# A hybrid attention and recurrence layer on eight cores: early weight loads on another queue, and the output weights, key rotation, root and norm factor moved

## The edit

It has seven parts. (1) The eight loads of early w_x columns leave SP's queue. ACT issues slab 0 before `par`, slabs 1 and 2 after it, and slab k+3 right behind its activation of slab k, for k from 0 to 4. (2) PE makes slab 0's third product before slab 1, and the first six products of `x_late(2)` before `spread_rstd`. (3) `own_gates` is cut at 3, 5 and 6 in place of 2, 4 and 5; after slice 3 it signals `g_half_done`, at which SP issues the first half of `w_out` (the recurrence's rows, now in the front half of the buffer); the other half waits for `g_ready` as before. (4) POOL rotates the late keys before it scales the latents; `output_lo(0)` stands before the products `yr`. (5) `half_rstd` leaves `gate_rinv` and is multiplied into the inverse root of attention's norm on POOL (`gated_rstd`); the reciprocal is taken at every fourth T. (6) Decays of tile 3 stand on ACT before the copies of the stacks; scan 0 stands behind `latT_l`, and the scan of tile 3 is cut in two halves, after S 3 and T 2. (7) SSR moves from group 1 to group 2; ACT's gate tanh, squares of states and copies of w_out stand at other steps.

```diff
         steps += [("R", 0) if last else ("S", 2 * g + 2)]
...
-        if g == 1:
+        if g == 2:
             steps += [("SSR",)]
...
         for k in range(KD):
-            load(wx_raw[:, k, EARLY], a["w_x"][k][:, EARLY], wx_in[k])
...
-        sync.wait_ge(g_ready, 1)
         for i, half in enumerate((slice(NC, 2 * NC), slice(0, NC))):
-            load(w_out[:, half, :], a["w_out"][half].rearrange("k p n -> p k n"), wout_in[i])
+            sync.wait_ge(g_ready if i else g_half_done, 1)
+            load(w_out[:, NC * i:NC * i + NC, :], a["w_out"][half].rearrange("k p n -> p k n"), wout_in[i])
...
-                if k >= 1:
-                    pe.wait_ge(h_lo, k + 1)
+                if k != 1:
+                    behind = max(k - 1, 0)
+                    pe.wait_ge(h_lo, behind + 2)
                     for c in tiles:
-                        mm = x_pass(k - 1, c, 2 * c, 1, (0, 1), False, k == KD)
+                        mm = x_pass(behind, c, 2 * c, 1, (0, 1), False, k == KD)
...
+                if k == KD // 2 - 1:
+                    mm.then_inc(g_half_done, 1)
...
-            pe.wait_ge(gT_copied, 1)
+            pe.wait_ge(ymT_lo, 1)
...
         x_early()
+        x_late(2, range(0, 1))
         spread_rstd()
-        x_late(2)
+        x_late(2, range(1, KD))
...
-        own_gates(0, 2)
+        own_gates(0, 3)
         transpose_latents()
-        own_gates(2, 4)
+        own_gates(3, 5)
         transpose_query_stack()
         transpose_key_stack()
-        own_gates(4, 5)
+        own_gates(5, 6)
...
+        def load_early_weights(k):
+            act.dma_start(wx_raw[:, k, EARLY], a["w_x"][k][:, EARLY]).then_inc(wx_in[k], 16)
+
...
+        load_early_weights(0)
         act.dma_start(par[:, :], a["par"]).then_inc(par_in, 16)
+        load_early_weights(1)
+        load_early_weights(2)
...
         for k in range(KD):
             input_hi(k)
+            if k + 3 < KD:
+                load_early_weights(k + 3)
             square_slab(k)
...
+        decays(3)
         act.wait_ge(qstT_ready, 1)
...
-        decays(3)
...
-        hi_after = {("T", 3): 0, ("T", 4): 1, ("T", 5): 2, ("T", 6): 3}
-        value_hi_after = {("T", 8): 0, ("S", 6): 1, ("T", 10): 2, ("T", 12): 3}
+        hi_after = {("T", 1): 0, ("T", 3): 1, ("S", 4): 2, ("T", 7): 3}
+        value_hi_after = {("S", 6): 0, ("T", 11): 1, ("T", 12): 2, ("T", 13): 3}
...
-            after(dve.tensor_scalar(gate_rinv[:, 2 * g:2 * g + 2], rinv[:, 2 * g:2 * g + 2], half_rstd[:, :], None, ALU.mult))
...
-        scan(0)
         scale_input(1)
...
             elif kind == "S":
                 row_max(step[1])
+                if step[1] == 3:
+                    scan_half(3, 0)
             elif kind == "T":
                 probs_lo(step[1])
+                if step[1] == 2:
+                    scan_half(3, 1)
+                if step[1] % UNITS == 0:
+                    reciprocal_sums(step[1] // UNITS)
...
+            after(pool.tensor_tensor(dst, dst, minus_half[:, 0:1], ALU.pow))
+            pool.tensor_tensor(dst, dst, half_rstd[:, :], ALU.mult).then_inc(ready, 1)
...
+        rope_keys(late)
         pool.wait_ge(kvsq_done, late.stop)
         latent_scale(r_kv[:, late], rstd2[:, late], ssq_kv[:, late], late, KVR, 1.0, rkv_ready)
-        rope_keys(late)
...
+        output_lo(0)
         pool.wait_ge(gT_copied, 1)
         for c in range(NC):
+            pool.wait_ge(scan_done, c + 1)
             pool.tensor_tensor(yr[:, c, :], gT[:, c, :], mh[c][:, OWN], ALU.mult).then_inc(yr_done, 1)
```

## The program it belongs to

```python
h = rmsnorm(x, norm_in_g)
z = h @ w_in
q_lat, kv_lat, k_rope, g_mla, x_rnn, g_rnn = split(z)      # 256, 128, 32, 512, 512, 512
q = rmsnorm(q_lat, q_norm_g) @ w_q_b                       # 8 heads x (64 + 32 rope)
kv = rmsnorm(kv_lat, kv_norm_g) @ w_kv_b                   # 8 heads x (64 key + 64 value)
y_mla = chunk_causal_attention(rope(q), rope(k), v)        # keys up to the end of the query's chunk of 64
xr = causal_depthwise_conv(x_rnn, conv_w, conv_b)          # width 4
r, i = sigmoid(block_diag(w_rg_a) xr + b), sigmoid(block_diag(w_rg_x) xr + b)
a = exp(-8 * r * softplus(-lru_param))
y_rnn = scan(h_t = a_t * h_(t-1) + sqrt(1 - a_t^2) * i_t * xr_t)
y = concat([rmsnorm(y_mla, out_norm_mla_g) * silu(g_mla), rmsnorm(y_rnn, out_norm_rnn_g) * silu(g_rnn)])
out = rmsnorm(x + y @ w_out, final_norm_g)
```

## Where the time went without the edit

| what | value |
|---|---|
| median of 3 runs | 178.89 us (177.45 to 179.32) |
| the profiled execution | 178.49 us |
| its span, slowest core (core 6) | 176.6 us |
| spans of the 8 cores | 168.0 to 176.6 us |
| busy on core 6: PE | 157.2 us (89%) |
| DVE | 117.7 us (67%) |
| ACT | 103.8 us (59%) |
| POOL | 78.3 us (44%) |
| moved by DMA | 20.04 MB, 113 GB/s in the mean |

### Its profile

One profiled execution on the slowest core, in us unless ns is written; L12 is line 12 of the kernel. 1 busy time (PEld: TensorE's weight loads), 2 busy tenths in 40 slices (PEclk: granted clock), 3 DMA queues, 4 the chain that ended last, 5 costly groups with the idle time before them and its releaser, 6 DMA issues.

```text
span 176.6 us, 2343 instructions; the slowest of 8 cores (168.0 to 176.6 us)
## 1 busy us (share of the span) xinstructions
PE 157.2 (89%) x846; PEld 123.5 (70%) x846; DVE 117.7 (67%) x176; ACT 103.8 (59%) x161; POOL 78.3 (44%) x99
## 2 busy tenths in 40 slices
PE   7849999979999999999999768999959979799960
PEld 7727888937858885976993436658848869599850
DVE  2549999157996728450373899999705896927761
ACT  4369796215109614958759946984768759733031
POOL 3065528299000005207714998230019999950121
PEclk9975999999999999999999999999996999999997
DMA  4799999599800027000000000006999000000002
GB/s 113 168 368 277 339 304 276 129 302 326 309 4 0 0 26 271 6 0 0 2 0 4 0 0 0 0 0 206 280 292 384 29 0 4 2 0 0 2 0 119
DMA packets 10219, 20.04 MB, mean 113 GB/s; under 512 B 1760, under 2 KB 6112, under 8 KB 10208
## 3 DMA queue, kind: packets, MB, share of 16 engines
q1 hardware_dynamic: 10064, 19.87, 36.0%
q10 hardware_dynamic: 144, 0.03, 0.1%
HBM read 19.37 MB, written 0.52 MB: 113 GB/s over the span
## 4 chain that ended last, share of the span: by engine, by line
PE 63%; DMA 11%; POOL 8%; DVE 7%; ACT 6%; issue 2%; SPq 1%; POOLq 0%; ACTq 0%; DVEq 0%
PE ps L348 24%; DMA w_out<-w_out 7%; PE ps L619 6%; PE ps L540 6%; PE ps L458 6%; DMA x_raw<-xT 4%; PE ps L493 4%; PE ps L567 3%; PE ps L428 3%; DVE gate_rinv L1004 2%; PE ps L437 2%; PE ps L552 2%; PE ps L474 2%; POOL rope_k L1168 1%; PE ps L403 1%
## 5 line engine op out<-in xcount | busy, mean ns | idle before, releaser
L348 PE MATMUL ps<-h_h,wx_h 128*128 128x512 f32 x60 | 18.9, 417 | 2.5 <-ACT h_h L678 2.5
L348 PE MATMUL ps<-h_h,wx_l 128*128 128x512 f32 x64 | 19.6, 407 | 0.0
L998 DVE TENSOR_TENSOR ptl<-ps,pth 128x256 fp32r<-128x256 f32 x32 | 12.0, 417 | 11.1 <-ACT pth L767 11.1
L348 PE MATMUL ps<-h_l,wx_h 128*128 128x512 f32 x64 | 19.2, 406 | 0.0
L458 PE MATMUL ps<-wl,h_h 128*128 128x320 f32 x64 | 17.8, 353 | 0.0
L348 PEld LDWEIGHTS ps<-h_h,wx_h 128*128 128x128 f32 x60 | 11.8, 200 | 6.5 <-POOL wx_h L1143 2.9
L348 PEld LDWEIGHTS ps<-h_h,wx_l 128*128 128x128 f32 x64 | 12.7, 201 | 2.7
L493 PE MATMUL ps<-w_gate,h_own 128*128 128x512 f32 x32 | 14.5, 595 | 0.0
L348 PEld LDWEIGHTS ps<-h_l,wx_h 128*128 128x128 f32 x64 | 12.5, 197 | 2.7
L458 PE MATMUL ps<-wl,h_l 128*128 128x160 f32 x64 | 14.1, 241 | 0.0
L678 ACT ACTIVATE h_h<-x_raw,par 128x1024 fp32r<-128x1024 f32 (+2 forms) x10 | 9.8, 976 | 7.0 <-DMA x_raw<-xT 7.0
(11 more groups left out here) (204 smaller groups left out, 412.9 us busy)
## 6 DMA issues: line engine op xcount, KB each, us to landing
w_gate<-w_gate SPq DMA_DIRECT2D x2, 2048.0 KB, 12.8
w_out<-w_out SPq DMA_DIRECT2D x2, 2048.0 KB, 14.6
x_raw<-xT SPq DMA_DIRECT2D x7, 512.0 KB, 10.4
wx_raw<-w_x SPq DMA_DIRECT2D x8, 128.0 KB, 9.2
wx_raw<-w_x SPq DMA_DIRECT2D x2, 512.0 KB, 13.4
w_ql<-w_ql SPq DMA_DIRECT2D x1, 1024.0 KB, 15.1
wq<-w_q SPq DMA_DIRECT2D x1, 768.0 KB, 4.8
wl_raw<-w_lat SPq DMA_DIRECT2D x1, 640.0 KB, 16.9
```

The costliest lines, as they stand in the source:

```text
L348: mm = pe.matmul(ps[:, b + half, :], l[:, k, P * c:P * c + P], r[:, k, HALF * half:HALF * half + HALF], start=(first and n == 0), stop=last)
L998: dve.tensor_tensor(ptl[v % 3][:, c], ps[:, 2 + v % 2, c], f32(pth[v % 3][:, c]), ALU.subtract).then_inc(pt_lo, 1)
```

## Measured

The kernel now needs 5.6% less time.

The changed kernel takes 168.4 us in the median of 4 runs (167.79 to 169.08), the kernel before, beside it, 178.33 (177.45 to 179.32). The ratio is 0.944, with a 95% interval from 0.937 to 0.951: 5.6% faster. The prediction was 167.0 with a range from 163 to 172.5. The profiled execution took 169.08 us. Time and direction came as forecast, but the head, one of the two largest terms, came out at nothing, and the stretches behind it at more than was forecast.

The account below looks back on a forecast made before the run. PE was taken to bound the slowest core, 6, with waits in the head and for w_out. Terms 4.2 + 1.4 + 1.4 + 4.8 + 0.9 - 0.8 = 11.9 us gave span 164.7, plus 1.9 and 0.4: 167.0 us, range 163 to 172.5.

Parts of the forecast that it names:

- Bounds: Whole kernel: slowest core 6 ends it, nearly all PE; behind the head it loses 4.8 us to core 1 through w_out.
- Head, 4.2 us: Start to sums of squares: earlier slab 0 low part (h_l) and no clock drop save 4.2 us on core 6, bounds 0.9 to 5.0.
- Late block, 1.4: Late x products: six slab 0 records for tile 2 fill PE's idle, saving 1.4 us, bounds 1.0 and 1.4.
- Rope, own_gates and decays, 1.4: From 94 to 118 us: half of PE's 2.84 us idle goes, saving 1.4 us, bounds 0 and 2.8.
- w_out 4.8: Load of w_out: earlier first half removes ACT's wait, PE's idle and the clock drop, saving 4.8 us, bounds 2.1 and 4.8.
- factor 0.9: Each Y: the half_rstd product leaves its path, saving 0.9 us beyond the w_out gain, bounds 0 and 1.8.
- new waits -0.8: Halves of scan(3) between T steps: waiting on POOL's products, with ptl queued behind, costs 0.8 us, bounds 0 and -2.4.
- The first (170.6): Rival: ACT's issues hold its activations (-2.0) and half scans wait out a POOL product (-1.6), giving 170.6 us; chance 0.25.
- the second's three parts: Rival: all PE idle closes, head 5.0, rope stage 2.8, factor 1.8, no new wait, giving 163.1 us; chance 0.13.
- PE starving for w_x, the third: Rival, in the head: late w_x landings idle PE at every slab and keep it at 1.2 GHz, giving 187 us; chance 0.04.
- the signs named against the forecast: Granted clock under 0.9 behind 12 us, POOL idle for wx_raw, or PE idle for ptl at PV 2 would make it wrong.

Follow-up runs that it names:

- e7: Changed kernel with ACT's squares of slab 0 cut in two halves, DVE's low part waiting half by half: 168.25 us, ratio 0.943.
- e8: Changed kernel with the squares of slab 0 in halves and the early w_x loads back on SP: 166.19 us, ratio 0.937.
- e1: Changed kernel with the eight early w_x loads issued by SP again, each ahead of its slab of x: 167.96 us, ratio 0.944.
- e2: Changed kernel with par as ACT's first issue, ahead of w_x of slab 0: 169.56 us, ratio 0.953.
- e4: Kernel before the change with only the early w_x loads moved to ACT, in the changed kernel's order: 179.15 us, ratio 1.009.
- e10: Changed kernel with decays of tile 3, scan 0 and reset 3 back at their earlier places: 171.32 us, ratio 0.965.
- e11: Changed kernel with half_rstd back in the gating of each Y and out of POOL's last norm: 172.59 us, ratio 0.972.

## Afterwards

### Why the prediction was right or wrong, point by point

- **Bounds.** Right: core 6's extra time behind the head was the transfer of w_out with the clock behind it. Both are gone, and all cores take 46.0 us from T 0 to the end of the last product.
- **Head, 4.2 us: wrong; it gave -0.1 on core 6 and -1.5 on core 1** (forecast 1.2). The step that failed is "I take 0.7 of that as reaching h_l of slab 0: it ends at 10.2". It ended at 11.71. Three things stood in its way. The 1.0 us of issue is slab 1's, and there the 0.7 came (on core 6 it is used at 10.12 in place of 10.82); slab 0's third piece had one w_x load ahead of it, 0.46 us of issue. The row of h_l in the earlier trace rows says that DVE waited for ACT's squares, which stand behind that piece; the prediction read that row's end and not its releaser (e7 and e8). And the piece got later, not earlier (e1 against e2, and e4). PE's idle stayed and so did the lower clock on core 6, 21.33 us for 80 records.
- By the Trainium skill (DMA: Bandwidth & Descriptors, Issuing engines are not separate DMA queues) a second issuing engine saves issue time alone. The prediction took that for a bound of the gain. The trace shows the saved issue time (0.46 us for the third piece), but no gain from it: the piece was used 0.3 to 0.95 us later than with SP's order, by e1 and e8 against their neighbours.
- **Late block, 1.4:** 1.35 on both cores. Right.
- **Rope, own_gates and decays, 1.4:** 2.5, inside the bounds of 0 to 2.8. "Half of the 2.84" was too careful: both of PE's waits closed whole, and 0.58 us at T 0 is what came in their place. They could close because scan 0, the decays and reset of tile 3 moved too, to which the prediction gave no price of their own: without that 2.2 us come back (e10). The last rotation addition took 1.32 us, not the 0.46 of the short row.
- **w_out 4.8, factor 0.9, new waits -0.8,** together 4.9: 6.1 on core 6. The new wait, for `ptl` behind a half scan, measured 0.90: right. Taken back alone in the changed kernel, w_out is worth 6.9 us and the factor 2.2 to 3.8, both more than their terms; in the order of the kernel before, cores without the stall gained only 1.3 in this stretch altogether. The terms depend on each other, since the copies of w_out and POOL's products now run under the first Y.
- **Behind the last product:** 0.2 us later on core 6, not forecast.
- **Sum.** Forecast 11.9 on core 6, measured 9.7: 4.3 too much in the head, 2.1 too little behind it. The time was met because these stand in part against each other; to that extent it is luck.
- **Rivals.** The first (170.6) has the wrong mechanism: an issue of 0.33 us at 8.47 ran beside an activation from 8.46 to 9.18. Of the second's three parts the rope stage came nearly whole, the head didn't, and the factor gave more than its 1.8 in e11. PE starving for w_x, the third, didn't come: PE is busy for all of 12 to 34 us. Two of the signs named against the forecast are there: the clock under 0.9 behind 12 us, and PE's idle for `ptl` at PV 2 (the 0.90 above, which the sum had priced at 0.8). The third, idle of POOL for wx_raw, is in both kernels (core 6: 5.28 us ahead of slab 1's w_x before, 3.47 after). The late block begins at 40.30 where 36 was forecast.

### What to carry to other kernels

Before a load is moved to another queue, ask which transfer is wanted first and what will be in flight beside it: issuing the rest sooner can make the first one later. Read the releaser of every row on which a term rests, not only its end. An edit's worth, read by taking it back, holds for the kernel that it is taken from; the parts here sum to more than the whole.

### What the runs showed of the hardware

The slowest core goes with the granted clock in the head. In the profile of the changed kernel and in those of all twelve experiments the core of the longest span is one of those with the lowest clock between 10 and 34 us (0.84 to 0.87 in ten of the thirteen, 0.93 in three). The price is 21.33 us for 80 records in place of 18.43, more than any single edit of the head gave. The same idle doesn't always cost it: in e11 PE idles 2.03 us at the same step in cores 1 and 2, and only core 2's clock falls (0.88 against 1.00).
